# Alternating the query and z units on TensorE, and ordering the first unit's products by halves of x

### What is the reference?

```python
h = rms_norm(x, g_pre)
proj = h @ w_in
qa, ka, va, za, qb, kb, vb, zb, gl = split(proj)
ya = chunked_relbias_attention(qa, ka, va, rel_bias) * silu(za)   # 8 heads, 9 chunks of 64
yb = sliding_window_gqa_sinks(qb, kb, vb, sinks) * silu(zb)       # 8 query heads, 2 kv heads
gates = sigmoid(gl)
merged = gates[0] * (ya @ w_branch_a) + gates[1] * (yb @ w_branch_b)
out = x + rms_norm(merged @ w_out, g_post)
```

### What was edited?

In the first unit, TensorE takes the products of high x with the high and then with the low weights for the first half of x's columns, then two matmuls on ones, and then the same for the second half; before, it took the high weights for all of x and then the low ones. Ten matmuls on ones run ahead instead of eight.

The units 10 to 25 are ordered anew. Before: eight Q units, then four z units of A, the first scores, and four z units of B. Now: Q, Q, z four times over (with all four z units of A), two z units of B, the first scores, and two z units of B. The host lays the weights out in the new order, and ScalarE and VectorE follow it in their splits.

```diff
-WARM = 8
+WARM, FILL = 10, 2
-U_VA, U_KB, U_VB, U_KA, U_Q, U_Z, U_G, U_M, U_O, UNITS = 0, 4, 5, 6, 10, 18, 26, 42, 50, 58
+U_VA, U_KB, U_VB, U_KA, U_G, U_M, U_O, UNITS = 0, 4, 5, 6, 26, 42, 50, 58
+U_Q = (10, 13, 16, 19)
+U_Z = ((12, 15, 18, 21), (22, 23, 24, 25))
...
 (ScalarE)
-            for hp in range(HP):
-                split_hi(U_Q + 2 * hp + 3)
-                split_hi(U_Q + 2 * hp + 4)
-                q_high(hp)
-            for u in range(U_Q + 11, U_Z + 7):
-                split_hi(u)
-            z_half(0)
-            split_hi(U_Z + 7)
-            exps(0)
-            split_hi(U_G)
-            split_hi(U_G + 1)
+            for u in range(U_Q[0], U_G - 1):
+                split_hi(u + 3)
+                for hp in range(HP):
+                    if u == U_Q[hp] + 1:
+                        q_high(hp)
+                if u == U_Z[0][-1]:
+                    z_half(0)
+                if u == U_Z[1][1]:
+                    exps(0)
...
 (VectorE)
-            for hp in range(HP):
-                split_lo(U_Q + 2 * hp + 3)
-                q_scale(hp)
-                split_lo(U_Q + 2 * hp + 4)
-                q_low(hp)
-            for u in range(U_Q + 11, U_Z + 7):
-                split_lo(u)
...
-            softmax_args(0)
-            z_gate(0)
-            for u in range(U_Z + 7, U_G + 2):
-                split_lo(u)
+            for u in range(U_Q[0], U_G - 1):
+                for hp in range(HP):
+                    if u == U_Q[hp] + 1:
+                        q_scale(hp)
+                split_lo(u + 3)
+                for hp in range(HP):
+                    if u == U_Q[hp] + 1:
+                        q_low(hp)
+                if u == U_Z[0][-1]:
+                    z_gate(0)
+                if u == U_Z[1][1]:
...
+                    softmax_args(0)
...
 (TensorE)
+            def keep_busy(n):
+                for i in range(n):
+                    pe.matmul(ps[:, BANK_WARM, 0:P], ones[:, :], ones[:, :], start=True, stop=True)
...
-                        for tile in range(TS):
-                            pe.wait_ge(x_hi, 1 + 2 * tile // TS)
-                            pe.matmul(ps[:, tile, :], x_tile(0, tile)[0], wh, start=True, stop=False)
-                        pe.wait_ge(first_lo, 1)
-                        for tile in range(TS):
-                            pe.matmul(ps[:, tile, :], x_tile(0, tile)[0], wl, start=False, stop=False)
+                        for half in range(2):
+                            tiles = range(half * TS // 2, half * TS // 2 + TS // 2)
+                            pe.wait_ge(x_hi, half + 1)
+                            for tile in tiles:
+                                pe.matmul(ps[:, tile, :], x_tile(0, tile)[0], wh, start=True, stop=False)
+                            pe.wait_ge(first_lo, 1)
+                            for tile in tiles:
+                                pe.matmul(ps[:, tile, :], x_tile(0, tile)[0], wl, start=False, stop=False)
+                            if not half:
+                                keep_busy(FILL)
...
+            pe.wait_ge(k_done, 2)
+            q_unit(0, 0)
+            q_unit(0, 1)
+            pe.wait_ge(k_done, HP + 1)
+            z_unit(0, 0)
+            q_unit(1, 0)
+            q_unit(1, 1)
+            z_unit(0, 1)
+            q_unit(2, 0)
+            q_unit(2, 1)
+            z_unit(0, 2)
+            q_unit(3, 0)
+            q_unit(3, 1)
+            z_unit(0, 3)
+            z_unit(1, 0)
+            z_unit(1, 1)
+            pe.wait_ge(q_done, HP)
+            scores_of(0)
+            z_unit(1, 2)
+            z_unit(1, 3)
```

More of the change, by code:

```diff
@@ L372, in z_half @@
             def z_half(br):
-                act.wait_ge(unit_done, U_Z + 4 * br + 4)
+                act.wait_ge(unit_done, U_Z[br][-1] + 1)
                 for t in range(TO):
@@ L555, in q_scale @@
                 cols = ps[:, BANK_Q[hp], :].rearrange("p (b n) -> p b n", b=2)
-                dve.wait_ge(unit_done, U_Q + 2 * hp + 2)
+                dve.wait_ge(unit_done, U_Q[hp] + 2)
                 dve.scalar_tensor_tensor(out=cols, in0=cols, scalar=HD ** -0.5,
@@ L724, in _ @@
                 k_low(1 + n, lambda j: k_a[:, 2 * n + j, :], cols)
-            for hp in range(HP):
-                split_lo(U_Q + 2 * hp + 3)
-                q_scale(hp)
-                split_lo(U_Q + 2 * hp + 4)
-                q_low(hp)
-            for u in range(U_Q + 11, U_Z + 7):
-                split_lo(u)
-            dve.wait_ge(bias_ready, BIAS_OPS)
-            dve.wait_ge(dist_ready, 2)
-            dve.wait_ge(nsink_ready, 1)
-            softmax_args(0)
-            z_gate(0)
-            for u in range(U_Z + 7, U_G + 2):
-                split_lo(u)
+            for u in range(U_Q[0], U_G - 1):
[9 more added lines that the diff above has]
+                if u == U_Z[1][1]:
+                    dve.wait_ge(bias_ready, BIAS_OPS)
+                    dve.wait_ge(dist_ready, 2)
+                    dve.wait_ge(nsink_ready, 1)
+                    softmax_args(0)
             for i in range(STEPS):
@@ L817, in mT_tile, with row_part @@
                 return mT_hi[:, k, t * P:t * P + P], mT_lo[:, k, t * P:t * P + P]
-            def row_part(u, bank, part):
+            def row_part(u, quarter, bank, part):
                 i, t = divmod(part, TO)
-                k = 2 * ((u - U_Z) % 4) + i
+                k = 2 * quarter + i
                 mm = three(ps[:, bank + t, :], x_tile(k, TH + t), w_row(u, i), k == 0, k == KT - 1)
@@ L833, in gate_part @@
                         pe.wait_ge(gate_read, TO * (g - 1) + part + 1)
-                    row_part(u, BANK_G, part)
+                    row_part(u, (u - U_G) % 4, BANK_G, part)
             def scores_of(s):
@@ L920, in out_part @@
                 return mm
+            def keep_busy(n):
+                for i in range(n):
+                    pe.matmul(ps[:, BANK_WARM, 0:P], ones[:, :], ones[:, :], start=True, stop=True)
             pe.wait_ge(consts, 1)
-            for i in range(WARM):
-                pe.matmul(ps[:, BANK_WARM, 0:P], ones[:, :], ones[:, :], start=True, stop=True)
+            keep_busy(WARM)
             for u in range(U_VA, U_KB):
@@ L987, in _, with q_unit, z_unit @@
                     mm.then_inc(vb_turned, 1)
[L989 to L1010, removed]
+            def q_unit(hp, br):
+                u = U_Q[hp] + br
+                pe.wait_ge(lo_ready, u + 1)
+                for k in range(KT):
+                    mm = three(ps[:, BANK_Q[hp], br * OWN:br * OWN + OWN], w_tile(u, k), x_cols(k, HALO), k == 0, k == KT - 1)
+                mm.then_inc(unit_done, 1)
+            def z_unit(br, quarter):
+                u = U_Z[br][quarter]
+                pe.wait_ge(lo_ready, u + 1)
+                for part in range(2 * TO):
+                    row_part(u, quarter, BANK_Z[br], part)
+            pe.wait_ge(k_done, 2)
[18 more added lines that the diff above has]
+            z_unit(1, 3)
             pe.wait_ge(ident_ready, 1)
@@ L1088, in lay_out @@
     units += [columns(w[:, c_ka + n * P:c_ka + n * P + P]) for n in range(HP)]
+    middle = {}
     for n in range(HP):
-        units += [columns(w[:, c_qa + n * P:c_qa + n * P + P]), columns(qb[:, n * P:n * P + P])]
-    units += [rows(a, i) for a in (w[:, c_za:c_za + HALF], zb) for i in range(4)]
+        middle[U_Q[n]] = columns(w[:, c_qa + n * P:c_qa + n * P + P])
+        middle[U_Q[n] + 1] = columns(qb[:, n * P:n * P + P])
+    for br, a in enumerate((w[:, c_za:c_za + HALF], zb)):
+        middle.update({U_Z[br][i]: rows(a, i) for i in range(4)})
+    units += [middle[u] for u in sorted(middle)]
     for c in (0, D, HALF, D + HALF):
```

### What did one profiled run look like?

The page is one execution under the profiler, slowest core; times in us unless marked ns, Lnnn a source line. Parts: engine busy times, 40 slices in busy tenths (PEclk is TensorE's granted clock), DMA queues, the critical chain, the costliest instruction groups (busy, mean ns, idle before and its releaser), DMA issues.

```text
span 281.3 us, 3883 instructions; the slowest of 8 cores (277.8 to 281.3 us)
## 1 busy us (share of the span) xinstructions
PE 266.6 (95%) x1519; PEld 232.6 (83%) x1519; DVE 175.4 (62%) x331; ACT 138.9 (49%) x236; POOL 26.5 (9%) x31
## 2 busy tenths in 40 slices
PE   7799999999999998779999999999999999999990
PEld 6588879988889997668898989989899788888880
DVE  1576054534457877778678585585855455878556
ACT  2467725243135766646472753835546434353430
POOL 2000110000001993001011010000000000000000
PEclk9999999999999999999999999999999999999998
DMA  6999975888579444455723223200005987542004
GB/s 132 320 323 352 344 254 130 146 188 230 208 187 337 149 149 149 152 139 168 225 84 132 77 75 122 79 28 2 0 0 145 302 295 255 202 150 75 2 0 149
DMA packets 13330, 45.39 MB, mean 161 GB/s; under 512 B 1520, under 2 KB 2544, under 8 KB 13184
## 3 DMA queue, kind: packets, MB, share of 16 engines
q1 hardware_dynamic: 11952, 39.33, 42.7%
q10 hardware_dynamic: 1360, 5.82, 8.7%
HBM read 44.07 MB, written 4.22 MB: 172 GB/s over the span
## 4 chain that ended last, share of the span: by engine, by line
PE 78%; DVE 9%; DMA 5%; ACT 4%; issue 2%; SPq 0%; POOLq 0%; POOL 0%; DVEq 0%; ACTq 0%
PE ps L795 20%; PE ps L797 20%; PE ps L796 20%; PE ps L877 5%; DVE act_lo L567 4%; ACT act_hi L369 3%; DMA w_raw<-w 2%; DMA xt_raw<-xt 2%; PE ps L846 2%; DVE w_lo L513 2%; PE ps L848 2%; PE ps L857 2%; PE ps L885 1%; PE ps L940 1%; PE ps L869 1%
## 5 line engine op out<-in xcount | busy, mean ns | idle before, releaser
L337 ACT ACTIVATE w_hi<-w_raw 128x1024 fp32r<-128x1024 f32 x57 | 60.0, 1058 | 61.5 <-PE ps L797 56.1
L513 DVE TENSOR_TENSOR w_lo<-w_raw,w_hi 128x1024 fp32r<-128x1024 f32 x57 | 70.6, 1244 | 23.0 <-ACT w_hi L337 22.6
L795 PE MATMUL ps<-w_hi,act_hi 128*128 128x512 f32 x170 | 69.1, 406 | 3.0 <-DVE w_lo L513 3.0
L797 PE MATMUL ps<-w_hi,act_lo 128*128 128x512 f32 x170 | 66.5, 391 | 0.0
L796 PE MATMUL ps<-w_lo,act_hi 128*128 128x512 f32 x170 | 66.2, 390 | 0.0
L795 PE MATMUL ps<-act_hi,w_hi 128*128 128x256 f32 (+2 forms) x144 | 44.8, 311 | 1.1 <-DVE w_lo L513 1.1
L796 PE MATMUL ps<-act_lo,w_hi 128*128 128x256 f32 (+2 forms) x144 | 44.7, 311 | 0.0
L797 PE MATMUL ps<-act_hi,w_lo 128*128 128x256 f32 (+2 forms) x144 | 44.5, 309 | 0.0
L795 PEld LDWEIGHTS ps<-w_hi,act_hi 128*128 128x128 f32 x170 | 32.0, 188 | 9.5 <-DVE w_lo L513 3.8
L797 PEld LDWEIGHTS ps<-w_hi,act_lo 128*128 128x128 f32 x170 | 31.9, 188 | 7.0
L796 PEld LDWEIGHTS ps<-w_lo,act_hi 128*128 128x128 f32 x170 | 32.0, 188 | 5.8
(11 more groups left out here) (123 smaller groups left out, 353.2 us busy)
## 6 DMA issues: line engine op xcount, KB each, us to landing
w_raw<-w SPq DMA_DIRECT2D x57, 512.0 KB, 4.5
x_sq<-x_rows SPq DMA_DIRECT2D x6, 512.0 KB, 17.5
rel_rows<-rel_line ACTq DMA_DIRECT2D x1, 3072.0 KB, 25.4
xt_raw<-xt SPq DMA_DIRECT2D x7, 384.0 KB, 11.9
bias<-rel_rows ACTq DMA_DIRECT2D x1, 2560.0 KB, 13.3
x_rows<-x_rows SPq DMA_DIRECT2D x2, 512.0 KB, 6.6
out<-out_rows SPq DMA_DIRECT2D x4, 192.0 KB, 2.0
w_raw<-w SPq DMA_DIRECT2D x2, 256.0 KB, 5.7
```

Source lines behind the costliest of these rows:

```text
L337: act.activation(w_hi[:, u % SLOTS, :], w_raw[:, u % RAW_SLOTS, :], ACT.Copy).then_inc(hi_ready, 1)
L513: dve.tensor_tensor(w_lo[:, u % SLOTS, :], w_raw[:, u % RAW_SLOTS, :], as_f32(w_hi[:, u % SLOTS, :]), ALU.subtract).then_inc(lo_ready, 1)
L795: pe.matmul(out_ap, lh, rh, start=start, stop=False)
L797: return pe.matmul(out_ap, ll, rh, start=False, stop=stop)
```

### How long did it take before?

| | before |
|---|---|
| time, median of 3 runs (lowest to highest) | 282.59 us (282.11 to 283.64) |
| the profiled execution: its own time | 283.43 us |
| the profiled execution: span, slowest core | 281.3 us (cores 277.8 to 281.3) |
| TensorE busy | 266.6 us, 95% |
| VectorE busy | 175.4 us, 62% |
| ScalarE busy | 138.9 us, 49% |
| TensorE in the chain that ended last | 78% |
| mean granted TensorE clock, by core | 0.991 to 0.998 |

### What was expected?

The prediction took TensorE, busy for 95% of the span, to bound the kernel. From 282.6 us it took 3.7 us for the Q stage and 1.2 us for the first unit: 277.7 us, between 276.4 and 279.8.

### Did it help?

New time over old: 0.9878, so faster.

| | after |
|---|---|
| time, median of 4 runs (lowest to highest) | 279.28 us (278.83 to 280.05) |
| the kernel before, beside it | 282.35 us (281.74 to 283.64) |
| ratio, with its 95% interval | 0.9878 (0.9846 to 0.9910) |
| the profiled execution: its own time | 279.10 us |
| the profiled execution: span, slowest core | 277.0 us (cores 274.6 to 277.0) |

The kernel is 3.1 us faster, and 4.9 us were forecast.

A forecast was written before the change was run, and what follows sets the result against it.

The forecast's parts named there:

- The Q stage: Q stage: one z unit per head pair's period nearly balances TensorE with VectorE's chain; 3.7 of 4.1 us of waits vanish.
- two still cover the first softmax: First scores: they move behind two z units fewer, but the remaining two still cover the first softmax; no cost counted.
- The first unit: Kernel start: three low-weight products move into TensorE's 2.06 us wait for x's second half; 1.2 us counted, at most 1.4.
- nearly everything behind is TensorE back to back: Rest of the kernel: TensorE runs almost without gaps, so both gains, 3.7 and 1.2 us, should reach the end.
- three products moved into the wait for x's second half, at the slow pace: Kernel start: three low-weight products fill part of TensorE's 2.06 us wait, saving about 1.3 us at the slow pace.

### Why was the prediction right in direction and too large in size?

**The main cause.** The new order of the Q and z units makes the kernel faster: TensorE's waits for split weights in the Q stage, 4.1 us in the mean of the cores, are gone. With this order alone it took 279.66 us, ratio 0.9900 to the kernel before (0.9862 to 0.9938), which can't be told from the whole change's 0.9878 (0.9846 to 0.9910). With the first unit's change alone it took 283.10 us, ratio 1.0022 (0.9988 to 1.0057).

**The Q stage: right mechanism, under-sized.** The prediction said that TensorE waits for split weights because VectorE's serial chain for a head pair is longer than two Q units, and that one z unit in each period balances the two. The new period was forecast at 8.53 us for VectorE and 8.7 us for TensorE. It measured 8.75 us from scale to scale, and in the stretch from 85 to 121.4 us TensorE, busy for 32.3 us before, was busy throughout. The term was 3.7 us, with 0.4 us kept back for splits that collide. All of the wait went, on every core (3.8 to 4.5 us, mean 4.1 us). Where the new order's own cost is also taken away, by leaving out the gating of branch B's z, the stretch from unit 4 to TensorE's last product is 4.8 us shorter than before (230.22 against 225.44 us, mean of the cores). That is more than the 4.1 us of idle time that the profile shows. The Trainium skill's page "Perfetto Trace Analysis" (section "Tensor Engine Instruction (MATMUL, LD_WEIGHTS)") says that a matmul's end in a profile is estimated, not observed. That fits: a product is shown for 0.39 us where the next one starts 0.23 us after it, so the first 0.16 us of a wait count as work. The second wait on the slowest core before shows it:

```profile
112.27 0.39 PE L797 MATMUL ps<-w_hi,act_lo 128*128 128x512 f32 x1
114.08 0.50 PE L795 MATMUL ps<-w_hi,act_hi 128*128 128x512 f32 x1 [1.42 <-DVE w_lo L513]
```

The starts are 1.81 us apart, 1.58 us more than the usual 0.23 us, and the wait is put at 1.42 us. Counted so from start to start, the waits for split weights cost 4.6 us in the mean of the cores, most of the 4.8 us.

**The step that failed: "two still cover the first softmax".** The prediction asked only whether the softmax itself is done in time behind two z units in place of four. It is: ScalarE's exponentials end at 132.1 us, 3 us before TensorE gets to turning their result. But behind them in the same queues stand two weight splits, the tanh of branch B's z and its gating, and TensorE must have that gating before the turn. On the slowest core the gating ends at 136.76 us, and TensorE waits 1.4 to 1.6 us on every core, which no core did before. This is a backlog of two engines, not one operation in the wrong place. With the tanh and the gating moved ahead of one split, the wait fell to 0.2 to 0.4 us, but 0.7 us came back before the products with the values, and 0.28 us in all were saved. With the gating's 1.28 us left out, both waits vanished and 1.58 us were saved. Of the 4.8 us from the Q stage, 3.2 us are left. That this is near the 3.7 us forecast is luck: the wait was put too small and the backlog at nothing, and the two errors offset each other in part.

**The first unit: won on some cores, and mostly given back 25 us later.** The prediction counted 1.2 us and let them reach the end because "nearly everything behind is TensorE back to back". In the profiled executions of the kernels before and after, the next block's products began 1.0 us earlier in the mean of the cores (12.66 to 11.68 us). Part of this is chance: x's second half, which the first unit waits for, was ready at 7.3 us before and at 6.9 us after. With the order of the units changed alone, so with the old first unit, they began at 11.76 us. And unit 4, after the v products, began only 0.25 us earlier (42.76 to 42.51 us). In between, TensorE waits up to 1.5 us for the diagonal of the norms, which hangs on the load of x's rows and was ready at 36.4 us before and 36.9 us after, in the mean. In the kernel before only one core waited there (0.6 us), so the trace showed hardly any wait to find; but on four of the others the diagonal came only 0.3 to 0.7 us ahead of TensorE, and the prediction should have asked for that.

When the diagonal's two products were put behind three of the last block's six tiles, the wait was gone and unit 4 began at 41.57 us; with the old first unit put back into that kernel it began at 43.13 us. The times are 277.99 us (ratio 0.9824, 0.9781 to 0.9868) and 279.42 us (0.9886, 0.9842 to 0.9929). The two intervals overlap, so the time doesn't settle it. The mean span of a core over the runs is 274.9 and 275.5 us. So where nothing behind takes it back, the new first unit is worth about 0.6 us, an estimate from these two means, and not 1.2 us.

**What the first unit's gain is made of.** The prediction gave it to three products moved into the wait for x's second half, at the slow pace. The rows show another part, the pace. On the slowest core of the kernel before, six products behind that wait of 2.06 us took 2.56 us from start to start of the groups (10.53 to 13.09 us), 0.43 us each:

```profile
10.53 2.75 PE L940 MATMUL ps<-w_lo,act_hi 128*128 128x512 f32 x6
```

With the ten matmuls on ones ahead and two between the halves, three such products take 0.68 us on the slowest core after (9.11 to 9.79 us), 0.23 us each. The Trainium skill's page "TensorE: Matmul & The Clock Gate" (section "Wait — 56ns, not 53.3ns?") gives 426.7 ns from start to start for 512 columns when the array is cold and 215.7 ns when it is warm. The trace agrees with the first figure, and its 0.23 us lie some 5% above the second.

The slow pace came and went with the old first unit. In the three kernels profiled with it, 18 of 24 cores were at the lower clock at some time between 7.4 and 15 us, by the clock's records and, ahead of the first of them, by the pace: 7 of 8 in the kernel before, 4 of 8 with the order alone, and 7 of 8 with the diagonal's products put later. In the five with the new first unit, 2 of 40 were. That goes with the second block's first product, at 12.66, 11.76 and 13.21 us with the old first unit and at 11.43 to 11.72 us with the new one. The change put in the matmuls on ones and the order by halves together, and no run separates the two.

**The sum.** In the mean of the cores: 4.8 us from the Q stage, less 1.6 us for the backlog, and 0.25 us from the first unit, make 3.45 us. The mean span of a core fell by 3.44 us (279.44 to 276.00 us). All of these are differences in the same timelines, so that they add up says only that no time was won or lost behind TensorE's last product. Over the runs the mean span fell by 3.1 us (279.0 to 275.9 us), as did the time, that of the slowest core. The first unit's 0.25 us are within what one execution can differ by: on the eight cores before, x's second half was ready at times from 6.4 to 9.0 us.

### What carries over to other kernels?

Where one engine waits for another's serial chain, work that loads the two differently can be put between, and the two periods are compared before and after. Work that is moved later takes its followers along: ask what stands behind it in the same engines' queues and who waits for the last of that. Time won early is worth what the nearest load-bound join behind it leaves; a join that shows no wait may have only a few tenths of a microsecond to spare.

### What did the runs show of the hardware?

TensorE's slow pace in the first unit is the lower of its two clock levels. On core 0 of the kernel before, the timeline and the busy time by stretch (granted clock third from the end) show both:

```profile
7.97 2.76 PE L940 MATMUL ps<-w_lo,act_hi 128*128 128x512 f32 x6
10.53 1.63 PE L943 MATMUL ps<-w_hi,act_lo 128*128 128x512 f32 x6
8.00:9.00 1.00, 1.00 (x4) 0.81 (x3) 0.96 (x2) 0.00 (x0) 0.00 (x0) 0.50 1.10 360
12.00:13.00 1.00, 1.00 (x6) 0.82 (x5) 0.43 (x1) 0.58 (x2) 0.00 (x0) 1.00 1.08 385
```

At a granted clock of 0.50, the level of 1.2 GHz, a product of 512 columns takes 0.43 us (10.53 less 7.97 us, for six); at 1.00, that of 2.4 GHz, 0.23 us, as the products behind 12 us do. On the slowest core of that kernel the column reads 1.00 for the slow products too, but the trace's first record of the clock there is at 13.13 us, which is where the pace rises. Ahead of the first record the 1.00 is no reading, and the pace has to be taken from the starts.

The clock can fall back in the first unit. With the old first unit and the diagonal's products put later, one core ran three products in 0.94 us and waited 0.98 us; from 7.47 us, within this wait, its granted clock is 0.50, and the next three took 1.65 us. The length of that wait alone doesn't decide it: with the order alone, a core waited as long, and its next three products took 0.96 us.

```profile
7.30 0.96 PE L940 MATMUL ps<-w_hi,act_hi 128*128 128x512 f32 x3 [0.98 <-ACT act_hi L342]
```
